# Second product of the SwiGLU FFN: high and low part of the activation in one 512-column product

### What is the reference?

```python
def swiglu_ffn(x, g, w_in, w_out):
    h = rms_norm(x, g)
    gate, up = jnp.split(h @ w_in, 2, axis=-1)
    return (jax.nn.silu(gate) * up) @ w_out          # (256 x 2816) @ (2816 x 1024)

def second_block(x, ...):
    for layer in range(2):
        x = x + 0.5 * swiglu_ffn(x, ffn1_norm[layer], ffn1_w_in[layer], ffn1_w_out[layer])
        ...                                           # a mixer, another one in each layer
        x = x + 0.5 * swiglu_ffn(x, ffn2_norm[layer], ffn2_w_in[layer], ffn2_w_out[layer])
    return rms_norm(x, final_norm)
```

### Which lines change?

In the four stages of the SwiGLU FFN, the first six of the eight output tiles of `down` are marked `wide`. High and low part of the activation now lie in one tensor `a2`, and for a wide tile one product streams both (2 x 256 columns) against the high weights, into the two halves of the PSUM bank. The product of the low weights goes on top of the first half, as before. `residual` then adds the second half to `h`, and the first half in a second instruction that waits for the first. Tiles 6 and 7, the first product of the FFN and all other stages keep their three products. (The diff also brings `up_add` and `up_mul`, which nothing calls with this setting, and puts `xh` and `xl` into one tensor at the same places.)

```diff
+WIDE_DOWN = 6
...
         down = self.tiles(stage, "down", f"{which}_out{l}", 0, 8, NFF, T2, "a")
+        for t in down[:WIDE_DOWN]:
+            t.wide = True
...
-        self.ah, self.al = sb("ah", [128, NFF, T1], F32R), sb("al", [128, NFF, T1], F32R)
+        self.a2 = sb("a2", [128, 2, NFF, T1], F32R)
+        self.ah, self.al = self.a2[:, 0], self.a2[:, 1]
...
         xh, xl, high, low = self.moving(tile, k)
+        if tile.wide:
+            part = m.a2 if tile.x == "a" else m.x2
+            for s in self.ahead(("hi", c), high, low, self.free("pd", tile.key) if begin else None):
+                e.wait_ge(*s)
+            e.matmul(self.buf("pd", tile.key), hi, part[:, :, k, tile.span], start=begin, stop=False)
+            for s in self.ahead(("lo", c)):
+                e.wait_ge(*s)
+            self.block_done(e.matmul(out, lo, xh, start=False, stop=end), c, j)
+            return
...
     def residual(self, stage, t, scale):
         e, n = self.e, t.key[2]
         H = self.m.h[:, n, T1 - T2:T1]
+        bank = self.buf("pd", t.key)
         for s in self.ahead(("dense", t.key)):
             e.wait_ge(*s)
-        e.scalar_tensor_tensor(H, self.buf("pd", t.key)[:, 0:T2], scale, H, ALU.mult, ALU.add).then_inc(
+        if t.wide:
+            e.scalar_tensor_tensor(H, bank[:, T2:2 * T2], scale, H, ALU.mult, ALU.add).then_inc(
+                *self.up("dv_small", ("res_low", stage, n)))
+            for s in self.ahead(("res_low", stage, n)):
+                e.wait_ge(*s)
+        e.scalar_tensor_tensor(H, bank[:, 0:T2], scale, H, ALU.mult, ALU.add).then_inc(
             *self.up("dv_out", ("res", stage, n), ("free", "pd", t.key)))
```

More of the change, by code:

```diff
@@ L142, in __init__ @@
         self.begin = self.end = None
+        self.wide = False
 def shifted(by, *spans):
@@ L680, in conv_ffn, with scaled_x @@
             self.step("dv", max(s + 1.8, s0 + 2.2), "act_lo", stage, j)
+        self.scaled_x(stage, r0)
+        self.step("ac", d0 + 2.5, "table")
+        self.evac_y(stage, down)
+        self.boundaries.append((int(self.now()), []))
+        self.post_norm(stage, self.now())
+    def scaled_x(self, stage, r0):
         for k in range(8):
@@ L684, in conv_ffn @@
             self.step("dv", r0 + 0.17 + 0.1 * k, "z_lo", stage, k)
[L685 to L688, removed]
     def swiglu(self, which, l, stage):
@@ L705, in swiglu @@
             self.keep("pd", v.key, s + 0.4)
-            self.hold("tb", g.end + 0.1, s + 1.2, (stage, j, 0))
+            late = 0.45 if v.wide else 0.0
+            self.hold("tb", g.end + 0.1, s + 1.2 + late, (stage, j, 0))
             self.step("dv", g.end + 0.1, "silu_in", stage, g, j)
             self.step("ac", g.end + 0.3, "silu", stage, j)
[L709 to L712, removed]
+            if v.wide:
+                self.hold("tb", s + 0.1, s + 0.9, (stage, j, 1))
+                self.step("dv", s + 0.12, "up_add", stage, j, v)
+                self.step("gp", s + 0.3, "up_mul", stage, j)
+            else:
+                self.step("gp", g.end + 0.5, "silu_scale", stage, j)
+                self.step("dv", s + 0.15, "silu_up", stage, j, v)
+            self.step("ac", s + 0.5 + late, "act_hi", stage, j)
+            self.step("dv", s + 0.8 + late, "act_lo", stage, j)
         if stage == 4:
@@ L1023, in __init__ @@
         x_at = self.top
-        self.xh, self.xl = sb("xh", [128, 8, T1], F32R), sb("xl", [128, 8, T1], F32R)
+        self.x2 = sb("x2", [128, 2, 8, T1], F32R)
+        self.xh, self.xl = self.x2[:, 0], self.x2[:, 1]
         self.h, self.u8 = sb("h", [128, 8, T1]), sb("u8", [128, 8, T1])
@@ L1294, in x_unused @@
 def x_unused(plan, stage):
-    return [] if stage == 0 else [("used", plan.final[stage - 1, "z" if STAGES[stage - 1][0] == "conv_ffn" else "x"])]
+    return [] if stage == 0 else [("used", plan.final[stage - 1, "x"]), ("used", plan.final.get((stage - 1, "z"), 0))]
 def conv_place(engine, stage, t):
@@ L1374, in block, with block_done @@
             e.wait_ge(*s)
-        last = e.matmul(out, lo, xh, start=False, stop=end)
-        events = [("dense", tile.key)] if end else []
+        self.block_done(e.matmul(out, lo, xh, start=False, stop=end), c, j)
+    def block_done(self, last, c, j):
+        tile, k = self.p.chunks[c][j]
+        events = [("dense", tile.key)] if k == tile.ks[-1] else []
         if j == len(self.p.chunks[c]) - 1:
@@ L2257, in run @@
             "v_out": self.v_out, "v_turned": self.v_turned,
-            "silu_in": self.silu_in, "silu_mul": self.silu_mul, "gated": self.gated, "merged_lo": self.merged_lo, "a_pad": self.a_pad,
+            "silu_in": self.silu_in, "up_add": self.up_add, "silu_mul": self.silu_mul, "gated": self.gated, "merged_lo": self.merged_lo, "a_pad": self.a_pad,
             "c_pad": self.c_pad, "zero_queries": self.zero_queries, "d_pad": self.d_pad, "lam_dots": self.lam_dots, "lam_sum": self.lam_sum,
@@ L2391, in silu_in @@
             done = [("silu_in", stage, j), ("free", "pd", t.key)]
+        if t.wide:
+            for s in self.ahead(("dense", t.key), *room):
+                e.wait_ge(*s)
+            self.both(dst, t).then_inc(*self.up("dv_out", *done))
+            return
         for s in self.ahead(("dense", t.key), ("rs", stage), *room):
@@ L2394, in silu_in, with both, up_add @@
         self.normed(dst, self.buf("pd", t.key)[:, t.span], stage, t.span).then_inc(*self.up("dv_out", *done))
+    def both(self, dst, t):
+        bank = self.buf("pd", t.key)
+        return self.e.tensor_reduce(dst, bank[:, 0:2 * T2].rearrange("p (a b) -> p b a", a=2), AX.X, ALU.add)
+    def up_add(self, stage, j, t):
+        e, key = self.e, (stage, j, 1)
+        for s in self.ahead(("dense", t.key), self.free("tb", key)):
+            e.wait_ge(*s)
+        self.both(self.buf("tb", key)[:, 0:T2], t).then_inc(
+            *self.up("dv_out", ("up_add", stage, j), ("free", "pd", t.key)))
     def silu_mul(self, l, t):
@@ L3032, in run @@
         steps = {
-            "y_acc": self.y_acc, "silu_scale": self.silu_scale, "h_acc": self.h_acc, "gated_add": self.gated_add, "load_ta": self.load_ta,
+            "y_acc": self.y_acc, "silu_scale": self.silu_scale, "up_mul": self.up_mul, "h_acc": self.h_acc, "gated_add": self.gated_add, "load_ta": self.load_ta,
             "load_td": self.load_td, "b_k_in": self.b_k_in, "load_btab": self.load_btab,
@@ L3062, in silu_scale, with up_mul @@
         e.tensor_tensor(b, b, m.rs[:, 0:T2], ALU.mult).then_inc(*self.up("gp_small", ("silu_scale", stage, j)))
+    def up_mul(self, stage, j):
+        e = self.e
+        g, v = (self.buf("tb", (stage, j, i))[:, 0:T2] for i in range(2))
+        for s in self.ahead(("silu", stage, j), ("up_add", stage, j)):
+            e.wait_ge(*s)
+        e.tensor_tensor(g, g, v, ALU.mult).then_inc(
+            *self.up("gp_small", ("act", stage, j), ("free", "tb", (stage, j, 1))))
     def h_acc(self, stage, k):
```

### Where does the old version spend its time?

One profiled execution on the slowest core, in us unless ns is written; L12 is line 12 of the kernel. 1 busy time (PEld: TensorE's weight loads), 2 busy tenths in 40 slices (PEclk: granted clock), 3 DMA queues, 4 the chain that ended last, 5 costly groups with the idle time before them and its releaser, 6 DMA issues.

```text
span 2186.9 us, 43460 instructions
## 1 busy us (share of the span) xinstructions
PE 2166.4 (99%) x17612; PEld 2087.2 (95%) x17612; DVE 1509.9 (69%) x2611; ACT 1195.7 (55%) x2060; POOL 296.7 (14%) x273
## 2 busy tenths in 40 slices
PE   9999999999999999999999999999999999999999
PEld 8899989999999999999999999999999999989999
DVE  6767686887578677779856656676656665886654
ACT  5655466665546555566655444455445444665443
POOL 1000112000100011210002210002210220232211
PEclk9999999999999999999999999999999999999999
DMA  7335436355633354455565655345555655435554
GB/s 259 116 126 143 135 109 199 115 176 177 215 120 125 110 153 140 134 166 171 186 196 197 194 184 180 128 129 181 185 189 176 194 184 185 153 118 172 184 186 133
DMA packets 97384, 356.63 MB, mean 163 GB/s; under 512 B 10928, under 2 KB 11056, under 8 KB 97056
## 3 DMA queue, kind: packets, MB, share of 16 engines
q1 hardware_dynamic: 94752, 342.47, 48.6%
q0 software_dynamic: 2000, 10.38, 1.7%
q10 hardware_dynamic: 432, 0.99, 0.1%
HBM read 352.68 MB, written 1.12 MB: 162 GB/s over the span
## 4 chain that ended last, share of the span: by engine, by line
PE 91%; DVE 5%; ACT 2%; issue 1%; DMA 1%; DVEq 0%; ACTq 0%; SPq 0%
PE pd L1364 26%; PE pd L1375 26%; PE pd L1372 25%; DVE wlo L2287 2%; PE pt L1530 1%; PE ps L1364 1%; PE pd L1546 1%; PE ps L1372 1%; PE ps L1375 1%; PE ps L1505 1%; ACT whi L1843 1%; PE ps L1739 1%; PE pd L1652 1%; PE pd L1560 1%; PE ps L1519 1%
## 5 line engine op out<-in xcount | busy, mean ns | idle before, releaser
L1843 ACT ACTIVATE whi<-raw 128x1024 fp32r<-128x1024 f32 x618 | 651.2, 1055 | 601.9 <-PE pd L1375 575.7
L1364 PE MATMUL pd<-xh,whi 128*128 128x256 f32 (+2 forms) x3328 | 973.1, 292 | 1.6 <-DVE tb L2795 1.1
L2287 DVE TENSOR_TENSOR wlo<-raw,whi 128x1024 fp32r<-128x1024 f32 x618 | 768.2, 1244 | 266.6 <-ACT whi L1843 264.6
L1375 PE MATMUL pd<-xh,wlo 128*128 128x256 f32 (+2 forms) x3319 | 941.5, 284 | 0.5 <-DVE wlo L2287 0.4
L1372 PE MATMUL pd<-xl,whi 128*128 128x256 f32 (+2 forms) x3319 | 941.2, 284 | 0.0
L1364 PEld LDWEIGHTS pd<-xh,whi 128*128 128x128 f32 x3328 | 627.6, 189 | 27.1 <-issue 21.0
L1375 PEld LDWEIGHTS pd<-xh,wlo 128*128 128x128 f32 x3319 | 626.2, 189 | 0.9 <-DVE wlo L2287 0.9
L1372 PEld LDWEIGHTS pd<-xl,whi 128*128 128x128 f32 x3319 | 624.7, 188 | 2.4
L1375 PE MATMUL pd<-ah,wlo 128*128 128x256 f32 (+1 forms) x992 | 280.6, 283 | 0.0
L1372 PE MATMUL pd<-al,whi 128*128 128x256 f32 (+1 forms) x992 | 279.6, 282 | 0.0
L1364 PE MATMUL pd<-ah,whi 128*128 128x256 f32 (+1 forms) x992 | 279.3, 282 | 0.0
(11 more groups left out here) (386 smaller groups left out, 3051.5 us busy)
## 6 DMA issues: line engine op xcount, KB each, us to landing
raw<-in_w SPq DMA_DIRECT2D x648, 512.0 KB, 3.6
TA<-scr POOLq DMA_DIRECT2D x2, 1392.0 KB, 11.7
C<-in_c POOLq DMA_DIRECT2D x1, 2432.0 KB, 10.8
TD<-scr POOLq DMA_DIRECT2D x2, 1056.0 KB, 8.5
TD<-scr POOLq DMA_DIRECT2D x2, 768.0 KB, 13.5
h<-in_h SPq DMA_DIRECT2D x4, 272.0 KB, 5.5
out<-result SPq DMA_DIRECT2D x4, 256.0 KB, 2.5
C<-in_c POOLq DMA_DIRECT2D x1, 800.0 KB, 14.5
```

The lines of the kernel that those rows point to most:

```text
L1364: e.matmul(out, hi, xh, start=begin, stop=False)
L1375: last = e.matmul(out, lo, xh, start=False, stop=end)
L1843: e.activation(m.whi[i][:, 0:n], m.raw[c % NRAW][:, 0:n], ACT.Copy).then_inc(*self.up("ac_hi", ("hi", c)))
L2287: e.tensor_tensor(m.wlo[i][:, 0:n], m.raw[c % NRAW][:, 0:n], m.whi[i][:, 0:n].bitcast(F32), ALU.subtract).then_inc(*self.up("dv_lo", ("lo" ...
```

### How long did it take before?

| | |
|---|---|
| time, median of 3 runs | 2189.09 us (2188.81 to 2192.85) |
| span of the profiled execution | 2186.9 us |
| TensorE matmul busy | 2166.4 us (99%) |
| VectorE busy | 1509.9 us (69%) |
| ScalarE busy | 1195.7 us (55%) |
| GpSimd busy | 296.7 us (14%) |
| chain that ended last | PE 91%, DVE 5%, ACT 2% |
| mean granted TensorE clock | 0.999 |

### What was expected?

The prediction took TensorE to bound the kernel where the change acts. 528 blocks saving 0.009 us each give 4.7 us, with the added VectorE work hidden in idle time: 2184.4 us, range 2181.8 to 2188.2 us.

### Faster or slower?

Change in run time: -0.16%.

| | before | after |
|---|---|---|
| time, median of 20 runs each | 2189.18 us (2188.33 to 2192.85) | 2186.15 us (2184.31 to 2187.87) |
| ratio after to before | | 0.9984, 95% interval 0.9977 to 0.9990 |
| span of the profiled execution | 2186.9 us | 2185.3 us |
| matmul instructions in the profile | 17612 | 17084 (528 fewer) |
| VectorE busy | 1509.9 us, 2611 instructions | 1519.5 us, 2635 instructions |

A forecast was written before the change was run, and what follows sets the result against it.

The forecast's parts named there:

- TensorE bounds the stretch: In `down` of the last stage 528 products run without a gap in 62.49 us; the other engines wait for TensorE.
- The ends of the stages, where `h` is waited for, do not change: At the end of each stage the last two tiles stay as they were, so nothing changes there.
- The two-step add is free: On VectorE 24 more residual instructions of 0.42 us, about 12 us with waits, fit under its idle time.
- What a block saves: In a wide tile's block, one product of 512 columns for two of 256 saves 0.006 to 0.012 us; 0.009 taken.
- the lower bound of the wide product: For 512 columns on TensorE: 0.213 us at 2.4 GHz plus 0.0117 us beside the columns once, 0.225 us.
- an upper bound: For 512 columns on TensorE: at most 0.231 us, from nine distances in 2.08 us between existing products.
- the classes: Chances for the kernel time: faster by over 0.2% 0.53, within 0.2% 0.41, slower 0.06.
- the two ends of the sum: Over 528 blocks in the four stages, the saving is 3.0 to 6.2 us.
- The rival that two-part reading slows the product: In the wide product, the two-part read costs time and turns the sum round; no own size, slower had 0.06.

### Why was the prediction right, and where its size was off?

**The main cause.** The kernel became 3.0 us faster because 528 times a product of 512 columns stands where two of 256 stood, each with its own weight load. One block went from 355.1 to 349.9 ns on TensorE, which never waits there: 528 x 5.2 ns = 2.7 us. From the start of the first changed `down` to the end of the kernel the profiled execution took 895.8 us instead of 898.4. The other 0.3 us lie within the uncertainty of the time, whose interval is 2.2 to 5.0 us. Whether the saved 5.2 ns belong to the product that is gone or to its weight load was not separated. With the merging alone undone (two products of 256 columns into the two halves of the bank, the two-step add kept) the kernel took 2188.76 us, before 2189.53 us on the same chip, a ratio of 0.9994 (0.9985 to 1.0003), a block took 355.1 ns again, and the same stretch to the end 898.5 us.

**TensorE bounds the stretch, and nothing of the change opens a gap: right.** In each of the four changed stages `down` went from 62.49 to 61.81 us, without an idle row on TensorE.

**The ends of the stages, where `h` is waited for, do not change: right.** The last two tiles were left as they were, and from the first wide product on every wait of TensorE over 0.15 us has its counterpart in the trace of before; TensorE's waits for VectorE's `wlo` are 1.0 us in two pieces in both kernels. The one new wait, 1.0 us for ScalarE at 949 us, lies 340 us ahead of the first wide product, in a stage without any; its cause is open.

**The two-step add is free: right.** VectorE was busy 1519.5 instead of 1509.9 us, and the 9.6 us lie in idle time: VectorE's idle time in front of `wlo` fell from 266.6 to 256.6 us, and behind the two adds of one tile it still waited 1.44 us for ScalarE. With the adds kept and the merging undone the time did not rise above before.

**What a block saves: the term that was mis-sized.** The prediction took 9 ns a block from a span of 6 to 12 ns; 5.2 ns were measured, just below the lower end. The step that failed is the lower bound of the wide product. It was worked out as 512 columns at 2.4 GHz plus what a product of 256 columns takes beyond 256 / 2.4 ns, 11.7 ns, all taken as a fixed cost per product that the merging would save once. What merging saved is 5.2 ns. The rest grows with the columns, so the wide product pays it as well: with the product cut to 320, 384, 448 and 512 columns it took 147.3, 177.0, 202.8 and 232.4 ns, 0.443 ns a column instead of 0.417. It comes with the split type fp32r: 512 columns took 231.5 ns in it with every other engine and the DMA at rest, and 216 ns in bfloat16 while VectorE, ScalarE and the DMA were busy. The figure that the same sum called an upper bound, 0.231 us read off ten products of 512 columns that the kernel before already had, was no bound: the wide product took 0.2328 us, slightly more. But it was close, and with it alone the sum would have been 3.0 us. Averaging it with the computed figure added 1.7 us too much.

**The time and the chances.** The forecast was 2184.4 us, in a range of 2181.8 to 2188.2 us, and 2186.15 us were measured. A gain over 0.2% had 0.53; the measured 0.16% falls in the class within 0.2%, which had 0.41. The time came out inside the range because the range was wide: it allowed a gain from 0.9 to 7.3 us. The bound of the classes, 4.4 us, lay between the two ends of the sum, so the mis-sized term also decided which class looked the likelier.

**The rival that two-part reading slows the product** had no hold: with low and high part side by side, read in one run of 512 columns, the product took 233.4 ns instead of 232.8 and the kernel 2186.83 us, a ratio to before of 0.9984 like the change's own.

### What carries over to other kernels?

Merging two products that share their stationary operand saves what a product costs beside its columns, and that is small once the moving operand has 256 columns: 5.2 ns of the 355 ns of a block here. Read the cost of the wide form from rows of the same type and width, if the kernel has any, rather than from columns at the granted clock. Merging should pay far more with few columns. With the products cut to 128 columns they still came 113 ns apart, most likely for their weight loads, so two of them would cost an estimated 2 x 113 ns, while one of 256 costs 118 ns. No run here merged such products.

### What did the runs show of the hardware?

- fp32r does not stream at one column per 2.4 GHz cycle even at the full granted clock: 231.5 ns for 512 columns against 216 ns in bfloat16, in the same place of one kernel. The products of fp32 showed two entries of 429 ns each, 4 x 214.5 ns for one product. Why fp32r pays about 7% is not settled by these runs.
- A product of 128 columns with its own weight load came every 113 ns, hardly faster than one of 256 columns at 117 to 118 ns. The first of a row, behind a product of 256 columns, took 59 ns, and from the second on the weight loads started 0.11 us apart.
- Two runs of 256 columns, far apart in SBUF, stream as fast as 512 adjacent ones (232.8 and 233.4 ns).
